# A hybrid DeltaNet and differential attention layer on eight cores: inverse levels on 64x64 tiles, early x loads, a split gate chain, a key ring and two streams of projection units

**Profiler page.** The page is one execution under the profiler, slowest core; times in us unless marked ns, Lnnn a source line. Parts: engine busy times, 40 slices in busy tenths (PEclk is TensorE's granted clock), DMA queues, the critical chain, the costliest instruction groups (busy, mean ns, idle before and its releaser), DMA issues.

```text
span 820.3 us, 16228 instructions; the slowest of 8 cores (808.8 to 820.3 us)
## 1 busy us (share of the span) xinstructions
PE 720.5 (88%) x6157; PEld 520.4 (63%) x6157; DVE 498.4 (61%) x1165; ACT 326.5 (40%) x738; POOL 230.1 (28%) x472
## 2 busy tenths in 40 slices
PE   2899679896899999999899989999998889986785
PEld 1576445775657556897566558895665468974542
DVE  3678564476578467655785575548856636365715
ACT  4655341336255342363453324444623232533511
POOL 1231035452120537211214564013035451102011
PEclk9899889998999999999999999999999999998599
DMA  6553121323020022220201221200210311023201
GB/s 190 153 175 139 9 74 41 86 60 87 15 54 14 19 73 67 63 75 2 58 1 32 70 70 40 60 28 17 54 32 22 91 40 34 22 84 97 71 26 52
DMA packets 46076, 49.05 MB, mean 60 GB/s; under 512 B 28912, under 2 KB 33712, under 8 KB 45872
## 3 DMA queue, kind: packets, MB, share of 16 engines
q1 hardware_dynamic: 46000, 48.02, 20.5%
HBM read 40.90 MB, written 7.11 MB: 59 GB/s over the span
## 4 chain that ended last, share of the span: by engine, by line
PE 58%; DVE 17%; ACT 7%; DMA 6%; issue 6%; POOL 3%; SPq 2%; ACTq 0%; POOLq 0%; DVEq 0%
PE bank L812 28%; PE bank L955 3%; DMA wst<-in_w 3%; PE bank L957 3%; PE bank L1072 3%; PE bank L1041 3%; PE bank L1016 2%; PE bank L935 2%; DVE Cv L1455 2%; DMA SC<-in_x 2%; DVE Ck L1455 2%; DVE W L1328 2%; PE bank L890 2%; PE bank L977 2%; PE bank L990 2%
## 5 line engine op out<-in xcount | busy, mean ns | idle before, releaser
L812 PE MATMUL bank<-xTh,W 128*128 128x512 f16 (+2 forms) x896 | 280.8, 370 | 0.0
L812 PE MATMUL bank<-xTl,W 128*128 128x512 f16 (+2 forms) x448 | 166.1, 371 | 0.0
L812 PEld LDWEIGHTS bank<-xTh,W 128*128 128x128 f16 x896 | 89.3, 100 | 81.7 <-issue 8.8
L812 PE MATMUL bank<-W,xTh 128*128 128x128 f16 x1280 | 114.8, 219 | 0.1
L812 PE MATMUL bank<-W,xTl 128*128 128x128 f16 x640 | 110.8, 219 | 0.0
L812 PEld LDWEIGHTS bank<-W,xTh 128*128 128x128 f16 x1280 | 100.3, 98 | 3.5 <-issue 1.8
L1774 POOL TENSOR_TENSOR TU<-TC,block 128x512 f32<-128x512 f32 x32 | 45.5, 1448 | 104.4 <-PE bank L990 95.5
L812 PEld LDWEIGHTS bank<-xTl,W 128*128 128x128 f16 x448 | 44.5, 99 | 32.3 <-issue 2.4
L812 PEld LDWEIGHTS bank<-W,xTl 128*128 128x128 f16 x640 | 62.6, 98 | 0.0
L1540 DVE COPY_PREDICATED TU<-level,bank 128x512 f32<-128x512 uint8 x64 | 45.2, 728 | 24.4 <-PE bank L957 24.1
L955 PE MATMUL bank<-TU,Ys 128*128 128x128 f32 x256 | 52.3, 287 | 6.4 <-ACT Ys L1079 6.3
(11 more groups left out here) (211 smaller groups left out, 1373.9 us busy)
## 6 DMA issues: line engine op xcount, KB each, us to landing
wst<-in_w SPq DMA_DIRECT2D x32, 512.0 KB, 3.8
SC<-in_x SPq DMA_DIRECT2D x16, 512.0 KB, 7.1
A<-g_scr SPq DMA_DIRECT2D x16, 256.0 KB, 4.4
a_scr<-A SPq DMA_DIRECT2D x16, 256.0 KB, 2.0
wst<-in_w_out SPq DMA_DIRECT2D x8, 512.0 KB, 3.4
keys<-in_c_keys SPq DMA_DIRECT2D x1, 1024.0 KB, 10.4
A<-a_scr SPq DMA_DIRECT2D x64, 8.0 KB
TC<-t_scr SPq DMA_DIRECT2D x16, 64.0 KB, 4.1
```

The costliest lines, as they stand in the source:

```text
L812: mm = pe.matmul(dst, lhs, rhs, start=start, stop=stop)
```

**Timings so far.**

- time, median of 3 runs: 820.64 us (818.16 to 823.0)
- profiled execution: its time, and the span of its slowest core: 822.07 us, 820.3 us
- spans of the eight cores: 808.8 to 820.3 us
- TensorE matmul busy: 720.5 us (88%), 6157 matmul records
- VectorE, ScalarE, GpSimd busy: 498.4 us (61%), 326.5 us (40%), 230.1 us (28%)
- chain that ended last, by engine: TensorE 58%, VectorE 17%, ScalarE 7%, DMA 6%, issue 6%, GpSimd 3%

**Computes.**

```python
h = rmsnorm(x, norm_w); proj = h @ w_in
gq, gk, gv, gz, gb, ga, dq, dk, dvv, dz = jnp.split(proj, split_pts, axis=-1)
# group A: gated DeltaNet
qkv = silu(causal_depthwise_conv(concat([gq, gk, gv]), conv_w))
beta = sigmoid(gb); g = -exp(a_log) * softplus(ga + dt_bias)
m = where(strict, (k*beta) @ k.T * decay, 0); t_inv = inverse(eye + m)     # per chunk
v_new = u_i - w_i @ state; o_i = qd_i @ state + a_i @ v_new                # chunk after chunk
state = state * exp(gl_i) + kd_i.T @ v_new
o_a = rmsnorm(o_a, gdn_norm_w) * silu(gz)
# group B: differential attention, two causal softmax maps with ALiBi, p0 - lam * p1
o_b = rmsnorm(diff_attention(dq, dk, dvv, slopes, lam), diff_norm_w) * (1 - lam_init) * silu(dz)
x = x + concat([o_a, o_b]) @ w_out; out = rmsnorm(x, final_norm_w)
```

**Patch.**

- **Inverse on compact tiles.** The merged blocks of the first two levels never reach outside the two 64x64 diagonal quarters of a chunk. `TU` and `Ys` now hold only these, 64 columns wide, the lower quarter on partitions 64 to 127. `y` of levels 0 and 1 is 8 matmuls of 64x64x64 (was 4 of 128x128x128), `z2` 16 (was 8), alternating between the upper and the lower quarter. Both quarters' results go to one PSUM bank, on different partitions. VectorE then writes one masked copy a level (was two). A new ScalarE step `full` copies the two quarters of U into a full 128x128 `UF`, which `s2` reads and waits for.
- **Early x loads.** The first four x tiles and the first three weight slices are issued at once, the second and third slice into buffers of their own (`wst1`, `wst2`); norm weights, identity, gate weights and convolution weights are issued from ScalarE's queue. The first key unit and the first value unit of the attention (`dv`) are computed by x tile: their four pieces each need one x tile, in 24 matmuls of 128 columns.
- **Split gate chain.** The gate step becomes five (`gate_in`, `gate_exp`, `gate_g`, `gate_sum`, `gate_out`) and two for lambda, one position apart, with projection pieces between them.
- **Key ring.** `Ck` holds six blocks of 512 keys (was four), so the next head's first two key units need not wait for the walk.
- **Two streams of units.** From head 1 on, units of the DeltaNet group (K, V, q, gz) and of the attention group (dz, dq, k, v) are two lists, each spread over a stretch of its own, merged by earliest possible start. `z` becomes two units. The lengths of the chains and all small offsets are new numbers. Loads of `w_out` start after the second `dv` unit of the last head, and `oin`, `oa` move to later positions.

```diff
+CB = 6
+PIECES = {"conv": 4, "dk": 4, "dv": 4, "z": 2, "q": 2, "dq": 2}
...
+FIRST_UNITS = "K0 v0 k0 V0 K1 v1 k1 V1 K2 v2 k2 V2 K3 v3 k3 V3 dq q gz dz"
+DELTA_UNITS = ("K0 V0 K1 V1 K2 V2 K3 V3 q gz",
+               "K0 V0 K1 V1 K2 V2 K3 V3 q gz",
+               "K0 V0 K1 V1 K2 V2 K3 V3 q gz",
+               "K0 V0 K1 V1 K2 V2 K3 V3 q gz")
+DIFF_UNITS = (None,
+              "dz dq k0 k1 k2 k3 v0 v1 v2 v3",
+              "dz dq k0 k1 k2 k3 v0 v1 v2 v3",
+              "dq dz k0 k1 v0 v1 k2 k3 v2 v3")
+DELTA = (None, (67.969, 111.101), (133.331, 178.538), (209.575, 252.241))
...
+DIFF = (None, (78.417, 139.498), (152.308, 215.972), (230.273, 283.793))
+CHAINS = ((58.813, 119.325), (122.524, 189.245), (192.684, 259.055), (259.405, 323.18))
...
+FIRST_WEIGHTS = (-0.739, -0.6, 3.365, 8.917)
...
+BY_TILES = [("conv", 0, 0), ("dv", 0, 0)]
+
+
+def piece_at(at, unit, p):
+    return at + (2 * p if unit in BY_TILES else p)
...
+                    ready.append((max(want, can, at), want, unit, stream))
+        at, _, unit, stream = min(ready)
+        stream.pop(0)
+        at = place(unit, at)
+    return placed, weights
...
+    for n, kind in enumerate(("gate_in", "gate_exp", "gate_g", "gate_sum", "gate_out")):
+        add(gates_at + LAG["gate_step"] * n, kind)
+    add(gates_at + LAG["lam_in"], "lam_in")
+    add(gates_at + LAG["lam_in"] + 1.5, "lam")
 
...
+            gram_at = max(silu_at[g] + LAG["gram"], gates_at + LAG["gates_gram"] + g * LAG["gram_step"])
...
+    x_read = ends_of[H - 1]["dv", 1]
...
+        add(wol_at + LAG["wo_step"] * k, "wol", k)
...
+    oa_at = max(oin_at + LAG["oa"], last_y + LAG["oa"], wol_at + LAG["wo_step"] * KT)
...
-        Ck = sb("Ck", [P, L])
+        Ck = sb("Ck", [P, CB * BLK])
...
-        TU = sb("TU", [P, 2, 2, GC, P])
-        Ys = sb("Ys", [P, GC, P])
+        TU = sb("TU", [P, 2, 2, GC, 64])
+        UF = sb("UF", [P, 2, GC, P])
+        Ysq = sb("Ys", [P, GC * P])
...
+        wst1 = Cv[:, :, :].rearrange("p u n -> p (u n)")
+        wst2 = UF[:, :, :, :].rearrange("p u c n -> p (u c n)")
...
+        def ck(h, i, n=1):
+
+            at = (GC * ((NG * h + i // GC) % CB) + i % GC) * P
+            return Ck[:, at:at + n * P]
...
+            sp.dma_start(xs[:, 1, :], x_d[P:2 * P, :]).then_inc(x_in[1], 16)
+            sp.dma_start(wst[:], first_weight(0)).then_inc(w_land, 16)
+            sp.dma_start(xs[:, 2, :], x_d[2 * P:3 * P, :]).then_inc(x_in[2], 16)
+            sp.dma_start(wst1, first_weight(1)).then_inc(w_first[0], 16)
+            sp.dma_start(xs[:, 3, :], x_d[3 * P:4 * P, :]).then_inc(x_in[3], 16)
+            sp.dma_start(wst2, first_weight(2)).then_inc(w_first[1], 16)
...
-                    if i == 0:
+                    if i < 4:
...
-                    wait(sp, w_lo, 2 * w)
-                    sp.dma_start(wst[:], w_d[GROUPS_W * WEIGHTS[w][0] + WEIGHTS[w][1]]).then_inc(w_land, 16)
...
+                    if w < NW - 1:
+                        continue
+
+                    wait(sp, w_lo, 2 * w if w >= NW else 2)
+                    sp.dma_start(wst[:], first_weight(w)).then_inc(w_land, 16)
...
+            def by_tiles(key, w):
+
+                dst, slot = pj_bank(key)[0], w % NW
+                return [(dst[:, i * P:(i + 1) * P], W[:, slot, part, k, :], xx[:, k, i * P:(i + 1) * P],
+                         k == 0 and m == 0, k == KT - 1 and m == 2)
+                        for i in range(GC) for k in range(KT) for m, (part, xx) in enumerate(((0, xTh), (0, xTl), (1, xTh)))]
...
+                        if h == 0 and j == 0:
+
+                            pe.wait_ge(x_lo, 2 * (p + 1))
+                            project(key, p, PIECES["conv"], w, by_tiles(key, w))
+                            continue
...
                     for c in range(GC):
+                        at = slice(c * 64, (c + 1) * 64)
                         if v < LEVELS - 1:
-                            mm = pe.matmul(SQ[:, c * P:(c + 1) * P], A[:, GC * g + c, :], TU[:, g % 2, 1, c, :],
+                            for r in HALF:
+                                mm = pe.matmul(SQ[r, at], A[r, GC * g + c, r], TU[r, g % 2, 1, c, :], start=True,
+                                               stop=True)
+                        else:
+
+                            mm = pe.matmul(SQ[0:64, at], A[64:P, GC * g + c, 0:64], TU[64:P, g % 2, 1, c, :],
                                            start=True, stop=True)
-                        else:
-
-                            mm = pe.matmul(SQ[0:64, c * 64:(c + 1) * 64], A[64:P, GC * g + c, 0:64],
-                                           TU[64:P, g % 2, 1, c, 64:P], start=True, stop=True)
                     mm.then_inc(sq_mm, 1)
...
-                    T_, U_ = TU[:, g % 2, 0, :, :], TU[:, g % 2, 1, :, :]
-                    if v < LEVELS - 1:
-                        for half in range(2):
-                            for c in range(2):
-                                pe.matmul(ZB[half][:, c * P:(c + 1) * P], Ys[:, 2 * half + c, :], T_[:, 2 * half + c, :],
-                                          start=True, stop=True)
-                                mm = pe.matmul(ZB[half][:, (2 + c) * P:(3 + c) * P], T_[:, 2 * half + c, :],
-                                               Ys[:, 2 * half + c, :], start=True, stop=True)
-                            mm.then_inc(z_mm, 1)
-                    else:
-                        for c in range(GC):
-                            mm = pe.matmul(ZB[0][0:64, c * 64:(c + 1) * 64], T_[0:64, c, 0:64],
-                                           Y2[:, c * 64:(c + 1) * 64], start=True, stop=True)
-                        mm.then_inc(z_mm, 1)
+                    T_, Z = TU[:, g % 2, 0, :, :], ZB[v % 2]
+                    for c in range(GC):
+                        if v < LEVELS - 1:
+                            for r in HALF:
+                                pe.matmul(Z[r, c * 64:(c + 1) * 64], Ys[r, c, :], T_[r, c, :], start=True, stop=True)
+                            for r in HALF:
+                                mm = pe.matmul(Z[r, (GC + c) * 64:(GC + c + 1) * 64], T_[r, c, :], Ys[r, c, :],
+                                               start=True, stop=True)
+                        else:
+                            mm = pe.matmul(Z[0:64, c * 64:(c + 1) * 64], T_[0:64, c, :], Ys[0:64, c, :], start=True,
+                                           stop=True)
+                    mm.then_inc(z_mm, 1)
...
                     pe.wait_ge(tu, TUZ * (NG * h + g + 1))
+                    pe.wait_ge(u_full, NG * h + g + 1)
...
                         wait(pe, oc_s, OT * h)
-                    pe.matmul(TR, TU[:, g % 2, 1, c, :], Rt[:] if i else vb[:, 0, :], start=True, stop=True)\
+                    pe.matmul(TR, UF[:, g % 2, c, :], Rt[:] if i else vb[:, 0, :], start=True, stop=True)\
...
+            for dst, src in ((nwrow, norm_w.to_broadcast([P, D])), (ident[:], c_ident), (wba, wba_d), (cw[:], conv_d)):
+                act.dma_start(dst, src).then_inc(pre_in, 16)
             act.wait_ge(ones_set, 1)
+            a_(warm[:], nhalf[:], ACT.Square).then_inc(warmed, 1)
...
+                elif kind == "full":
+                    h, g = a
+                    act.wait_ge(tu, TUZ * (NG * h + g) + LEVELS - 1)
+                    for r in HALF:
+                        op = a_(UF[r, g % 2, :, r], TU[r, g % 2, 1, :, :])
+                    op.then_inc(u_full, 1)
...
-                        a_(Ys[:, :, :].rearrange("p c n -> p (c n)"), SQ[:]).then_inc(y_sb, 1)
-                    else:
-                        a_(Y2, SQ[0:64, 0:GC * 64]).then_inc(y_sb, 1)
+                    wait(act, z_mm, TUZ * gi + v)
+                    r = slice(0, P if v < LEVELS - 1 else 64)
+                    a_(Ys[r, :, :].rearrange("p c n -> p (c n)"), SQ[r, 0:GC * 64]).then_inc(y_sb, 1)
...
-                        if j < NG and h:
-                            dve.wait_ge(ks_mm, (NT - 1) * (h - 1) + GC * j + 3)
-                            dve.wait_ge(ds_mm, (NT - 1) * (h - 1) + min(GC * (j + 1), NT - 1))
+                        if j < NG and NG * h + j >= CB:
+                            of, block_of = divmod(NG * h + j - CB, NG)
+                            dve.wait_ge(ks_mm, (NT - 1) * of + GC * block_of + 3)
+                            dve.wait_ge(ds_mm, (NT - 1) * of + min(GC * (block_of + 1), NT - 1))
...
-                    for half in range(2 if v < LEVELS - 1 else 1):
-                        dve.wait_ge(z_mm, TUZ * gi + 2 * v + half + 1)
-                        if v < LEVELS - 1:
-                            cs = slice(2 * half, 2 * half + 2)
-                            op = dve.copy_predicated(TU[:, g % 2, :, cs, :],
-                                                     level[:, v, :, :][:, :, None, :].to_broadcast([P, 2, 2, P]),
-                                                     ZB[half][:].rearrange("p (s c n) -> p s c n", s=2, c=2))
-                        else:
```

(45 more changed lines are left out.)

553 lines of the change are left out of this document (325 added, 228 removed), and 4 rows, old and new, of the table OFFSETS.

**Outcome.** Change in run time: -4.6%.

The changed kernel took 782.62 us (median of 4 runs, 780.14 to 785.45) against 820.85 for the kernel before on the same chip: a ratio of 0.9537 (95% interval 0.9494 to 0.958), 38 us faster. 755 was forecast, within 727 to 808. The inverse levels gave 20 to 28 us of the 31 that were forecast for them, the order of work 10 to 18 instead of 35. In some executions the cores of one die are granted a lower clock and the time is longer; all times and ratios here leave such executions out.

What follows compares the result with a forecast made beforehand. TensorE was taken as the bound in the long stretch, with idle time open elsewhere. 35 us for the order and 31 for the levels took 822 to 756, about 755 on the median's scale; range 727 to 808, its own 727 to 775.

Steps and rivals of the forecast that it cites:

- inverse levels: Levels 0 and 1 on TensorE: quarters run side by side, 1.73 us a level instead of 2.69, -31 us for 32 levels.
- the order of work: New order at the start, gates, head 1's first keys, long stretch and tail: 35 us less in all.
- The first rival: In `y` and `z2` the quarters take turns, +19 us for the levels, total about 805; chance 0.25.
- `full` and the masked copies: `full` hidden behind the third level, fewer VectorE copies not on the bound: 0, or 12 us if `full`'s cover were gone.
- The gates, -8: From 88.8 to 110 us: projection pieces fill 5.6 of 10.8 us of stalls and the clock rises, between 3 and 12.
- head 1's first keys, -10: From 176 to 212 us: the ring puts projection pieces between the walk's steps; at most 13, at least 0.
- The start, -6: First 30.3 us: first projection piece behind the second tile's transposes, near 20 us; gain between 2 and 10.
- of 19.8 us idle about 9 are open: At the start TensorE must still wait some 10.5 us for the first tile; the rest of its idle time could be won.
- The long stretch, -3: From 212 to 728 us, 25.2 us idle: more pieces in heads 1 and 2, new neighbours; between -12 and +10.
- a little more to hide behind: Long stretch: chains of heads 1 and 2 get 66 pieces instead of 60 and 59, covering `s3` or `s1`; part of -3.
- The tail, -8: From 728 us to the end: 4 for the `w_out` slice wait, 4 for steps standing closer; between -20 and +10.
- The walk as the bound: Rival: shorter levels leave `s1`, `s2`, `s3` waiting on VectorE or ScalarE, total 830; chance 0.05.

**Why the prediction was right and wrong.**

- **Inverse levels, -31: right in mechanism and near in size.** The quarters run side by side, 0.61 and 1.08 us as against 0.61 and 1.12 forecast; 28 us with the levels alone, 20 on top of the new order. The first rival (taking turns) is what the run with the quarters in turn looks like, and it cost 27 to 29. The Trainium skill ("TensorEngine Tiling (Array Packing)", "Restrictions and Gotchas") states that different row tiles cannot access one PSUM bank at the same time. The trace does not agree for two that write different partitions of it: their passes start every 0.03 us, and the measurement decides.
- **`full` and the masked copies at nothing: right.** `s2` waits for `Rt` alone.
- **The gates, -8, and head 1's first keys, -10: right in kind and near in size** (-6.5 and -11.4). The two stalls left were forecast at 2.6 us each and are 3.25 and 2.25. Undoing the first cost 4 to 5 us. Head 1's keys were not tested by themselves: the run without the ring upset the whole order.
- **The start, -6: wrong.** The step that failed is "of 19.8 us idle about 9 are open". The first piece came 6 us earlier, but the change had also put the convolution weights' load into the wait ahead of the first tile, which I had read as free; and the stretch behind it is not TensorE's but that of tile 13, squared at 66.70 before, 65.20 after and 65.21 with an earlier start. Time won ahead of it could not be kept; it came with the late constants moved.
- **The long stretch, -3: wrong**, +10.4, and the largest miss. The step that failed is "a little more to hide behind": it counted pieces between steps and not what stands ahead of `vn` on ScalarE, for which TensorE waited 18.2 us of the whole span instead of 12.3. The loss came with the order (30.1 us idle there with the old levels in it). The one such step that was moved gave 7 to 8 us; the rest is spread over waits of about 1 us, and its cause stays open.
- **The tail, -8: mis-sized**, -2.0. The loads of `w_out` do come sooner, but the term took the 4.04 us wait as gone, where a single buffer goes on making waits and `vn` now stands behind two of them. With a second buffer the forecast's first 4 us come to about 3, within the noise.
- **The walk as the bound: not so.** Waits for `vn` and `S` together went from 23.3 to 21.7 us.
- **The range.** 782.62 lies within 727 to 808 only because the range was stretched to reach the first rival; the forecast's own range, 727 to 775, missed it. So did two of its signs: the first piece came at 24.0 us and not near 20, the last at 688.5 and not near 670.

**What to carry to other kernels.**

Count what a small tile saves from one pair of rows and from the list: two quarters only run together where neighbours in the list use different ones. When a start is moved ahead, look for the next arrival that does not move with it (here one x tile behind small constants) before the gain is booked. On an in-order engine the price of a moved step is what stands behind it: a copy that the critical walk needs must not follow a step that waits for another engine or for a load.

**What the runs showed of the hardware.**

- A single-precision pass of 64x64 starts 0.058 us after the one before in the same quarter, a pair of quarters every 0.058.
- With the convolution weights apart, one x tile of 512 KB took 12 us from its issue (52.8) to its use (65.2) behind small constants, with the DMA engines 6 to 22% busy from 52 to 62 us. The Trainium skill ("DMA: Bandwidth & Descriptors", "Two DMAs through the same engine are not ordered") states that within one queue of one DMA engine descriptors start in order, though they need not finish so. The trace is in line with that, as moving the constants removed the wait.
- A stall of 4.15 us cost 7 to 8: behind it the granted clock was 0.50 (1.2 GHz), after 5 us in which TensorE had been busy 1.09, and `s3` took 0.79 us instead of 0.38.
